# The opening of an encoder trunk: order of the first loads, the first turns and the first products

**Profiler page.** How to read it: one execution, slowest core, us unless ns; L and a number is a source line. 1 busy time by engine, 2 the same in 40 slices (tenths; PEclk the granted TensorE clock), 3 DMA queues, 4 the chain that set the end, 5 groups by cost and what they waited for, 6 DMA issues and landing times.

```text
span 751.9 us, 8815 instructions
## 1 busy us (share of the span) xinstructions
PE 684.2 (91%) x3254; PEld 454.6 (60%) x3254; DVE 365.8 (49%) x732; ACT 150.6 (20%) x355; POOL 36.4 (5%) x35
## 2 busy tenths in 40 slices
PE   1999998999998999969779999899999899997976
PEld 0677787888745854424247878788874585442422
DVE  2212256756778753273261033675862467325425
ACT  1202232223002232101131121132210223211111
POOL 1000030010010000000000002100200000000000
PEclk9999999999999999989999999999999999997999
DMA  8999343689979969999999232259999506999994
GB/s 262 373 337 398 122 149 114 255 343 379 379 312 356 327 197 354 367 370 356 373 384 388 102 126 112 112 224 342 390 346 340 205 11 214 326 363 374 357 367 171
DMA packets 125453, 213.79 MB, mean 284 GB/s; under 512 B 7178, under 2 KB 86112, under 8 KB 120288
## 3 DMA queue, kind: packets, MB, share of 16 engines
q1 hardware_dynamic: 122272, 211.57, 79.7%
q10 hardware_dynamic: 3136, 1.63, 1.0%
HBM read 212.13 MB, written 1.05 MB: 284 GB/s over the span
## 4 chain that ended last, share of the span: by engine, by line
PE 63%; SPq 17%; DVE 8%; DMA 5%; issue 3%; ACT 2%; POOL 0%; DVEq 0%; ACTq 0%; POOLq 0%
PE psum L1763 24%; SPq L605 16%; PE psum L2023 6%; PE psum L2168 4%; PE psum L2050 4%; PE psum L1839 4%; PE psum L2083 4%; PE psum L1717 4%; DMA ring<-in_w_ada 3%; PE psum L2196 2%; DMA ring<-in_w_e_up 2%; PE psum L1984 2%; PE psum L1880 2%; PE psum L1824 1%; PE psum L2209 1%
## 5 line engine op out<-in xcount | busy, mean ns | idle before, releaser
L1763 PE MATMUL psum<-hT,ring 128*128 128x256 f32 x768 | 169.9, 379 | 0.0
L1763 PEld LDWEIGHTS psum<-hT,ring 128*128 128x128 f32 x768 | 145.7, 190 | 20.5 <-issue 0.8
L2168 PE MATMUL psum<-ring,work 128*32 128x512 f32 (+2 forms) x480 | 100.2, 624 | 15.6 <-DMA ring<-in_w_e_up 15.6
L2168 PEld LDWEIGHTS psum<-ring,work 128*32 128x32 f32 (+2 forms) x480 | 33.0, 135 | 80.2 <-issue 68.2
L1717 PE MATMUL psum<-ident,work 128*128 128x128 f32 (+2 forms) x262 | 40.3, 287 | 20.7 <-DVE work L1118 8.5
L1763 PE MATMUL psum<-work,ring 128*128 128x256 f32 x256 | 56.2, 380 | 1.9 <-DVE work L1303 1.1
L2196 PE MATMUL psum<-ring,work 128*32 128x512 f32 (+2 forms) x256 | 52.4, 615 | 5.4 <-DMA ring<-in_w_e_down 4.3
L2023 PE MATMUL psum<-ring,work 128*128 128x512 f32 (+1 forms) x160 | 55.9, 508 | 0.0
L1717 PEld LDWEIGHTS psum<-ident,work 128*128 128x128 f32 (+2 forms) x262 | 30.5, 143 | 41.3 <-issue 18.9
L1763 PEld LDWEIGHTS psum<-work,ring 128*128 128x128 f32 x256 | 48.4, 190 | 10.0 <-DVE work L1303 2.0
L1319 DVE SCALAR_TENSOR_TENSOR work<-ring,c_act,work 128x2048 f32<-128x2048 f32 x21 | 49.6, 2362 | 1.6 <-DMA ring<-in_w_ada 1.4
(11 more groups left out here) (244 smaller groups left out, 744.5 us busy)
## 6 DMA issues: line engine op xcount, KB each, us to landing
ring<-in_w_ada SPq DMA_DIRECT2D x20, 2048.0 KB, 8.1
ring<-in_w_in SPq DMA_DIRECT2D x12, 2048.0 KB, 11.0
ring<-in_w_e_down SPq DMA_DIRECT2D x16, 1024.0 KB, 10.2
ring<-in_w_e_gate SPq DMA_DIRECT2D x64, 256.0 KB, 5.7
ring<-in_w_e_up SPq DMA_DIRECT2D x64, 256.0 KB, 5.8
ring<-in_w_e_down SPq DMA_DIRECT2D x32, 512.0 KB, 10.0
ring<-in_w_e_gate SPq DMA_DIRECT2D x20, 512.0 KB, 8.7
ring<-in_w_e_up SPq DMA_DIRECT2D x20, 512.0 KB, 8.7
```

Source lines behind the costliest of these rows:

```text
L1763: ins = nc.tensor.matmul(psum[:, b, m * S:(m + 1) * S], w[:, q, a + m * P:a + (m + 1) * P], src[:, q, :], start=q == 0, stop=q == k - 1)
L2168: ins = nc.tensor.matmul(psum[k * width:(k + 1) * width, 4 + i % 2, :], hE[:, q, i * P + k * width:i * P + (k + 1) * width], w[:, k, m, :] ...
```

**Timings so far.**

| | before |
|---|---|
| time, median of 3 runs | 756.07 us (755.76 to 758.44) |
| the profiled execution | 754.02 us, span 751.9 us, mean granted clock 0.978 |
| PE busy | 684.2 us (91%) |
| DVE busy | 365.8 us (49%) |
| ACT busy | 150.6 us (20%) |
| DMA | 213.79 MB, mean 284 GB/s |
| chain that ended last | PE 63%, SyncE's queue 17%, DVE 8%, DMA 5% |

**Reference program.**

```python
def rmsnorm(x, g):
    y = x * lax.rsqrt(jnp.mean(x * x, axis=-1, keepdims=True) + EPS)
    return y * g
for l in range(DEPTH):
    mod = jax.nn.silu(c) @ w_ada[l] + b_ada[l]            # w_ada[l]: 1024 x 6144
    sh1, sc1, gt1, sh2, sc2, gt2 = jnp.split(mod[:, None, :], 6, axis=-1)
    h = rmsnorm(x, g_mix[l]) * (1 + sc1) + sh1
    x = x + gt1 * mixer(h, ...)                           # starts with h @ w_in[l]
    h = rmsnorm(x, g_ffn[l]) * (1 + sc2) + sh2
    x = x + gt2 * moe(h, ...)                             # 16 experts, top 2
```

**Patch.** x is loaded in two tiles with a signal each, by a SyncE that doesn't wait for c. The biases of modulations 1 and 2 are issued by ScalarE after the last first block and not after the squares. VectorE norms tile 0 before it takes the mean square of tile 1. TensorE turns x's first tile, the parameter rows and x's second tile ahead of the first products. ScalarE and VectorE copy the turned blocks 1 to 3 before the first row copy and the first block.

```diff
-        x_loaded = signal("x_loaded")
+        x_loaded = [signal(f"x_tile{t}_loaded") for t in range(T)]
...
         def _(sp):
 
-            sp.wait_ge(c_loaded.sem, 16)
-
...
                 if n == 0:
-                    sp.dma_start(x_sb[:, :, :], x[0].rearrange("(t p) d -> p t d", p=P)).then_inc(x_loaded.sem, 16)
+                    for t in range(T):
+                        sp.dma_start(x_sb[:, t, :], x[0, t * P:(t + 1) * P, :]).then_inc(x_loaded[t].sem, 16)
...
-            act.wait_ge(x_loaded.sem, 16)
             for row in range(T):
+                act.wait_ge(x_loaded[row].sem, 16)
                 square(row, 0, D, 0).then_inc(first_squares.sem, 1)
-            load_bias(1)
-            load_bias(2)
...
+            for b in range(1, 4):
+                act.wait_ge(*xnT_ready(0, 1 if b == 1 else 3))
+                nc.scalar.activation(hT[:, 2 * b, :], psum[:, 2 + b // 2, b % 2 * S:(b % 2 + 1) * S], ACT.Identity) \
+                    .then_inc(first_raw.sem, 1)
             first_row_copy(0)
-            act.wait_ge(*xnT_ready(0, 1))
             first_block(0)
-            for b in range(1, 4):
-                if b == 2:
-                    act.wait_ge(*xnT_ready(0, 3))
-                nc.scalar.activation(hT[:, 2 * b, :], psum[:, 2 + b // 2, b % 2 * S:(b % 2 + 1) * S], ACT.Identity)                     .then_inc(first_raw.sem, 1)
             first_row_copy(1)
             first_block(1)
...
             for i in range(2, 4):
                 first_row_copy(i)
                 first_block(i)
+            load_bias(1)
+            load_bias(2)
...
             for t in range(T):
                 ve.wait_ge(*first_squares(0, t + 1))
                 mean_square(mean_sq[:, t:t + 1], sumsq[:, t, 0:1], D).then_inc(ms_ready.sem, 1)
-            for t in range(T):
                 norm_tile(0, t + 1, t)
...
+            for b in range(1, 4):
+                ve.wait_ge(*xnT_ready(0, 2 if b == 1 else 4))
+                nc.vector.tensor_copy(hT[:, 2 * b + 1, :], psum[:, 4 + b // 2, b % 2 * S:(b % 2 + 1) * S]) \
+                    .then_inc(first_raw_dve.sem, 1)
             first_modulation(0)
-            ve.wait_ge(*xnT_ready(0, 2))
             first_block(0)
-            for b in range(1, 4):
-                if b == 2:
-                    ve.wait_ge(*xnT_ready(0, 4))
-                nc.vector.tensor_copy(hT[:, 2 * b + 1, :], psum[:, 4 + b // 2, b % 2 * S:(b % 2 + 1) * S])                     .then_inc(first_raw_dve.sem, 1)
...
-            first_products(0)
+            turn_x(0, 0, [0])
             pe.wait_ge(params_loaded.sem, 16 * 6)
             turn(psum[:, 1, 0:NROWS], rows[0:NROWS, :]).then_inc(cols_psum.sem, 1)
-            turn_x(0, 0, [0])
+            turn_x(0, 0, [1])
+            first_products(0)
             pe.wait_ge(*pick_ready(0))
             first_columns(0)
-            turn_x(0, 0, [1])
```

**Effect.** The kernel needs nearly the same time, 0.45% less.

The kernel after takes 752.33 us (median of 20 runs, 748.26 to 756.40), the kernel before 755.83 us (20 runs, 751.31 to 759.16). The ratio is 0.9955, 95% interval 0.9936 to 0.9975: 3.4 us less, between 1.9 and 4.8. The profiled execution took 752.76 us, its span is 750.9 us, its mean granted clock 0.976.

The account below looks back on a forecast made before the run. It took TensorE, waiting for the first w_ada chunk, as the bound where the change acts; 1.1 + 1.6 + 0.8 = 3.5 us, less a few tenths, gave 752.9 us, 3.2 us less than before, range 750.0 to 755.9.

Parts of the forecast that it names:

- What bounds the opening: Up to the first products TensorE waits for the first w_ada chunk; from there to the first layer's attention's end, others wait for TensorE.
- The wait for c: At the start SyncE no longer waits for c; a second issue for x takes part back, about 1.1 us stays.
- The biases: During the first w_ada chunk's transfer, biases no longer move beside it: up to 2.7 us, counted as 1.6 us.
- The clock: At the first products and units: a faster clock or a low-clock start was possible; nothing counted for either.
- a saving of 1.7 us on the products: Turns just ahead of the first products could leave a faster clock and save up to 1.7 us; not counted.
- slow units: Without turns in between, the 16 units could start at the low clock, up to 3.5 us more; not counted.
- The order behind the products: Between products and columns the nine turns (1.73 us) go, about 0.7 us of scalar copy stays: about 0.8 us more.
- the moved work on x: Before the first products: work on x is done before the chunk lands, so its move costs nothing.
- The sum: Over the opening: 1.1 + 1.6 + 0.8 = 3.5 us gained, which should reach the end, less a few tenths.

**Why the prediction was right, and which of its steps were not.**

The prediction said 752.9 us, 3.2 us less than before; 752.33 us and 3.4 us less were measured. The total came this close by luck: the opening gained more than was predicted, and less of its gain arrived at the end.

Some words first. The chunk is the first 2 MB of w_ada. The products are the 16 matmuls of c with it, the columns are the 8 matmuls that pick the columns of their result, the units are the 16 matmuls behind them, and the latents follow. A turn is a transpose on TensorE. The opening is the time up to the latents.

**The main cause.** The chunk lands 4.15 us earlier, at 12.83 us where it landed at 16.98 us, because SyncE no longer waits for c and the biases no longer move beside it. With only the loads changed and the old order of the work, the opening was 4.23 us shorter and the ratio to the kernel before 0.9963 (0.9938 to 0.9987), which the times can't tell from the 0.9955 of the full change. With the full change except for the biases, which were put back to their early place, the ratio was 0.9998 (0.9972 to 1.0024).

**What bounds the opening.** The prediction had TensorE wait for the first w_ada chunk, and all that follows wait for TensorE. This held for the kernel before. In the kernel after the turns end only 0.29 us before the chunk lands.

**The wait for c, sized 1.1 us.** Held: the transfer starts 1.18 us earlier. With the wait for c, the single load of x and VectorE's old order of mean squares and norms left in and all else changed, the opening was 1.05 us longer.

**The biases, sized 1.6 us.** The mechanism held and the term was too small. With only the biases put back the chunk took 2.02 us longer (12.69 against 10.67 us). With the new order, the wait for c and the single load of x, moving only the biases behind the last first block took the transfer from 13.44 to 10.7 us, 2.7 us. The four traces with early biases have 12.69 to 13.64 us, the four with late ones 10.0 to 10.7 us. The Trainium skill says in "DMA: Bandwidth & Descriptors", "Issuing engines are not separate DMA queues", that transfers issued by different engines run on the same 16 DMA engines and interleave; by that, loads of ScalarE delay a chunk of SyncE, and these traces agree with their 2.0 to 2.7 us. Of the 2.97 us by which the transfer is shorter in the kernel after, 0.95 us is more than the first of these pairs gives; the transfers with early biases differ by as much among themselves.

**The clock, counted as nothing.** This is the step that failed in the opening. The prediction weighed a saving of 1.7 us on the products against slow units and took neither. The products did take 1.92 us and not 3.64, and the units stayed at 3.69 us. In the traces this goes with the time that TensorE idles between the turns and the products. With 0.29 us, or none, the products took 1.92 us. With only the biases put back the idling was 2.28 us, the products took 3.64 us, the columns 1.84 us and the units 6.25 us; the opening lost 7.1 us against the kernel after. With the order changed and the loads left as before, the idling was 2.71 us, the products took 3.14 us, the granted clock in the columns was 0.50 (1.2 GHz), the opening was 1.05 us longer than before, and the ratio was 1.0013 (0.9986 to 1.0040). The same order with late biases had no idling there, products of 1.92 us, an opening 5.8 us shorter and a ratio of 0.9968 (0.9941 to 0.9996). So the new order pays only together with the late biases: these bring the chunk to the end of the turns, and the order puts the turns there. In the traces it is then worth 2.59 us of the opening over the changed loads alone.

The idling is not all that decides. In the kernel after with VectorE work added behind the turns, the products followed the turns without a gap and yet took 2.82 us. Each of these kernels has one trace, so how often the products of the kernel after run fast from their first matmul isn't known.

**The order behind the products, sized 0.8 us.** Held. From the end of the products to the first unit it is now 2.91 us (14.79 to 17.70), and it was 3.76 us (20.76 to 24.52), 0.85 us less. That the moved work on x costs nothing held in this trace, where the turns end 0.29 us before the chunk lands. In the two traces with products right behind the turns, the chunk had landed by then and the products waited for the turns, in one of them for about 0.4 us (10.0 us of transfer from 2.16 us, products at 12.55 us).

**The sum and how much of it arrives.** The opening gained 6.82 us and not 3.5: the products start 4.25 us earlier (1.18 + 2.97 for the load, and 0.1 us behind it), take 1.72 us less, and the order gives 0.85 us. Against a second trace of the kernel before it gained 6.1 us. The prediction let its sum arrive at the end less a few tenths; of this one 3.4 us arrived (1.9 to 4.8). That later stages absorb most of whatever comes early isn't borne out: with the opening held back by 11.1 us the kernel was 9.7 us slower (5.8 to 13.5).

In the traces part of what is missing has names. From the latents to the end the kernel after took 729.7 us, two traces of the kernel before 723.9 and 727.1 us, and the kernel with the new order and late biases 725.2 us. The kernel after has a fall of the granted clock, to 0.75 over 478.4 to 488.8 us, behind a stretch in which VectorE holds TensorE up: 2.6 us on 36 matmuls, as much as is missing against the second trace of before. Against the first, 5.8 us are missing; this fall is 2.6 us of them, and 1.4 us more is a w_ada chunk that was waited for 8.83 us and not 7.45. The second trace of before waited 9.01 us, so this is chance of an execution. The other 1.8 us have no name. Seven other traces don't have the fall near 480 us; three of them have a smaller or equal one near 120 to 130 us.

The cause of the smaller gain in the timed runs stays open. Either the shift makes such falls likelier, or 20 executions only drew more of them, or the opening gains less on average than in its one trace. Two facts allow the last: with no gap ahead of them the products still took 2.82 us in one trace, and the kernel with the new order and late biases, 5.8 us ahead at the latents, was profiled in the fastest of its ten executions (749.30 us, median 754.91).

**What to carry to other kernels.**

A load that nobody needs yet still takes engine time from the one that everybody waits for: here 0.5 MB of biases cost 2.0 to 2.7 us of transfer. Work of TensorE that was done ahead of a wait paid when it ended as the data landed. When it ended 2.3 to 2.7 us earlier, its gain was lost: the opening was 7.1 us longer than in the kernel after in one trace, and 1.05 us longer than in the kernel before in the other. Size both sides of the wait together before either is moved. A gain of the opening measured in one pair of traces should be checked against a second trace of both kernels, since single executions differ by as much.

**What was not expected of the hardware.**

In the run with the old loads and the new order, the clock fell 0.6 us after the products began, behind 2.71 us of idling, although TensorE had been at work for 3.8 us before that. In the run with only the biases put back, the products, behind 2.28 us of idling, were slow from their first matmul, and products, columns and units together took 5.1 us more than in the kernel after (3.64 + 1.84 + 6.25 against 1.92 + 1.02 + 3.69). Whether the clock had risen and fallen there, or had not yet risen, isn't shown.

The recorded clock can't be relied on at the start of a trace. In the run with the biases put back it reads 1.00 over products that took 3.64 us and units that took 6.25 us (stretch, length, busy times, granted clock, DMA share, GB/s):

```profile
14.80:18.60 3.80, 3.64 (x16) 0.60 (x16) 0.00 (x0) 0.00 (x0) 0.00 (x0) 1.00 1.01 358
...
22.20:28.30 6.10, 6.04 (x16) 4.95 (x17) 0.00 (x0) 0.00 (x0) 0.00 (x0) 1.00 1.05 392
```

The durations there tell the level; the record of this trace first reads under 1.00 near 120 us. The Trainium skill warns in "TensorE: Matmul & The Clock Gate", "Seeing it yourself", that the trace events of the clock gate were observed to be unreliable; these lines agree.

The time of single executions follows the mean granted clock. In 42 timed executions of the kernel before the clock lay between 0.964 and 0.983, and the fitted slope was 3.9 us for 0.01 of it (correlation -0.69); in the 20 of the kernel after it was 3.1 us for 0.01.
